# The last normalisation of a two-block network: two of its eight output tiles are weighted by ScalarE and multiplied on GpSimd instead of VectorE

### What does this kernel compute?

```
def rms_norm_2(x, g, eps=RMS_EPS):
    xf = x.astype(jnp.float32)
    y = xf * lax.rsqrt(jnp.mean(xf * xf, axis=-1, keepdims=True) + eps)
    return (y * g.astype(jnp.float32)).astype(x.dtype)
...
        x = h + 0.5 * swiglu(rms_norm_2(h, ffn2_norm[l]), ffn2_gate[l], ffn2_up[l], ffn2_down[l])
    return rms_norm_2(x, final_norm)
```

### What does the change do?

Three edits go together. ScalarE multiplies tiles 0 and 1 of x by their weight and writes them to `tmp[0]` and `tmp[1]`; these two instructions stand in its program behind the last square and ahead of the last `root`. VectorE multiplies six tiles (2 to 7) instead of eight. GpSimd waits for the factor and for each weighted tile, multiplies the two and writes tiles 0 and 1 of x. SyncE sends tiles 2 and 3 first, then 0 and 1 (behind GpSimd's second product), then the rest as before.

```
@@ act_program
             for l in range(LAYERS):
                 layer(l)
+            for j in range(2):
+                act.activation(tmp[j][:], x[:, j, :], ACT.Copy, scale=col("final", j)).then_inc(*inc("final", "final", j))
             root(6, "end")
@@ dve_program
             root("end")
             dve.wait_ge(*at("rstd", "end"))
-            for j in range(DT):
+            for j in range(2, DT):
                 dve.wait_ge(*at("x_sq", "end", j))
                 dve.scalar_tensor_tensor(x[:, j, :], x[:, j, :], col("final", j), rstd[:], ALU.mult, ALU.mult).then_inc(*inc("y", "y", j))
@@ pool_program
             for l in range(LAYERS):
                 layer(l)
+            pool.wait_ge(*at("rstd", "end"))
+            for j in range(2):
+                pool.wait_ge(*at("final", j))
+                pool.tensor_tensor(x[:, j, :], tmp[j][:], rstd[:], ALU.mult).then_inc(*inc("y_pool", "y_pool", j))
@@ sp_program
-            for j, n in ((0, 2), (2, 2), (4, 2), (6, 1), (7, 1)):
-                sp.wait_ge(*at("y", j + n - 1))
+            for j, n in ((2, 2), (0, 2), (4, 2), (6, 1), (7, 1)):
+                sp.wait_ge(*(at("y", j + n - 1) if j else at("y_pool", 1)))
                 sp.dma_start(y_out[:, j:j + n, :], x[:, j:j + n, :]).then_inc(*land(f"d_side{j}", "out", j))
```

### Where does the old version spend its time?

How to read it: one execution, slowest core, us unless ns; L and a number is a source line. 1 busy time by engine, 2 the same in 40 slices (tenths; PEclk the granted TensorE clock), 3 DMA queues, 4 the chain that set the end, 5 groups by cost and what they waited for, 6 DMA issues and landing times.

```text
span 2570.0 us, 27643 instructions
## 1 busy us (share of the span) xinstructions
PE 2528.9 (98%) x11501; PEld 2051.6 (80%) x11501; DVE 1243.8 (48%) x1771; ACT 952.4 (37%) x1297; POOL 176.1 (7%) x173
## 2 busy tenths in 40 slices
PE   8999999999999999999999999999999999999998
PEld 5678678888888888877788888888888777888886
DVE  6686666664343333356643333433333566533333
ACT  5466543342232222346432222322222355422221
POOL 1121000000001110000011100011100000011100
PEclk9999999999999999999999999999999999999999
DMA  7433123332222222322322223222223322222231
GB/s 289 143 124 127 50 82 115 131 115 98 98 99 99 99 98 101 128 83 66 98 99 98 95 92 110 98 98 99 99 99 104 118 74 83 98 94 92 96 114 66
DMA packets 41790, 267.73 MB, mean 104 GB/s; under 512 B 5593, under 2 KB 5977, under 8 KB 12098
## 3 DMA queue, kind: packets, MB, share of 16 engines
q1 hardware_dynamic: 37824, 257.44, 29.3%
q0 software_dynamic: 2592, 7.10, 0.8%
q10 hardware_dynamic: 1250, 1.42, 0.2%
HBM read 262.78 MB, written 4.21 MB: 104 GB/s over the span
## 4 chain that ended last, share of the span: by engine, by line
PE 95%; DVE 3%; issue 1%; ACT 1%; DMA 0%; SPq 0%; DVEq 0%; ACTq 0%
PE ps L413 29%; PE ps L415 29%; PE ps L414 29%; PE ps L974 1%; PE ps L696 1%; PE ps L653 1%; PE ps L713 1%; PE ps L1008 1%; PE ps L581 0%; PE ps L667 0%; PE ps L995 0%; DMA early<-ada_in 0%; PE ps L583 0%; PE ps L582 0%; DVE wlo L1673 0%
## 5 line engine op out<-in xcount | busy, mean ns | idle before, releaser
L1673 DVE TENSOR_TENSOR wlo<-raw,whi 128x2048 fp32r<-128x2048 f32 x211 | 483.6, 2292 | 1065.7 <-ACT whi L1146 1065.7
L413 PE MATMUL ps<-ahi,whi 128*128 128x512 f32 x2272 | 896.1, 394 | 1.2 <-ACT tmp L1342 0.8
L415 PE MATMUL ps<-alo,whi 128*128 128x512 f32 x2272 | 885.3, 390 | 0.0
L414 PE MATMUL ps<-ahi,wlo 128*128 128x512 f32 x2272 | 884.7, 389 | 0.0
L1146 ACT ACTIVATE whi<-raw 128x2048 fp32r<-128x2048 f32 x211 | 403.9, 1914 | 884.8 <-PE ps L415 882.6
L413 PEld LDWEIGHTS ps<-ahi,whi 128*128 128x128 f32 x2272 | 426.8, 188 | 95.2 <-issue 7.8
L415 PEld LDWEIGHTS ps<-alo,whi 128*128 128x128 f32 x2272 | 426.7, 188 | 89.9
L414 PEld LDWEIGHTS ps<-ahi,wlo 128*128 128x128 f32 x2272 | 427.1, 188 | 89.3 <-issue 2.6
L413 PE MATMUL ps<-hhi,whi 128*128 128x512 f32 x1008 | 393.1, 390 | 3.3 <-DVE hhi L2331 3.3
L414 PE MATMUL ps<-hhi,wlo 128*128 128x512 f32 x1008 | 392.2, 389 | 0.0
L415 PE MATMUL ps<-hlo,whi 128*128 128x512 f32 x880 | 342.3, 389 | 0.0
(11 more groups left out here) (393 smaller groups left out, 1724.9 us busy)
## 6 DMA issues: line engine op xcount, KB each, us to landing
raw<-wstream SPq DMA_DIRECT2D x221, 1024.0 KB, 4.8
raw<-wstream SPq DMA_DIRECT2D x24, 512.0 KB, 5.1
early<-ada_in SPq DMA_DIRECT2D x8, 1024.0 KB, 20.5
strip<-bias_strips POOLq DMA_DIRECT2D x16, 256.0 KB, 3.9
x<-x_in SPq DMA_DIRECT2D x2, 1024.0 KB, 6.8
bias_strips<-bias_by_distance POOLq DMA_DIRECT2D x1, 2048.0 KB, 16.4
y_out<-x SPq DMA_DIRECT2D x3, 512.0 KB, 2.7
bd<-lru_in ACTq DMA_DIRECT2D x2, 256.0 KB, 3.4
```

The costliest lines, as they stand in the source:

```text
L413: pe.matmul(out, wh, rhi, start=start, stop=False)
L414: pe.matmul(out, wl, rhi, start=False, stop=False)
L415: return pe.matmul(out, wh, rlo, start=False, stop=stop)
L1673: dve.tensor_tensor(lo_of(u)[:], raw[r][:], hi_of(u)[:].bitcast(F32), ALU.subtract).then_inc(*inc("lo_dve", "lo", u))
```

### What were the times without the change?

| | |
|---|---|
| median of three executions | 2569.94 us (2569.05 to 2570.11) |
| the profiled execution, its own time | 2571.31 us |
| its span in the trace | 2570.0 us |
| mean granted TensorE clock over the span | 0.998 |
| factor `rstd` written (end of line 1692) | 2561.83 us |
| first of the eight products starts | 2561.86 us |
| first output DMA issued | 2563.30 us |

### What happened to the run time?

Run time stayed within half a per cent, up by 0.14%.

The kernel after takes 2573.09 us (median of 22 runs, 2571.19 to 2574.56), the kernel before beside it 2569.03 (22 runs, 2567.42 to 2571.32). The ratio is 1.0014, with a 95% interval from 1.0008 to 1.0020: slower by 2 to 5 us, and within the 0.2% that was counted as no change. The forecast was 2572.3, between 2570.4 and 2574.4.

What follows compares the result with a forecast made beforehand. TensorE, busy for 98% of the span, was taken to bound the kernel, leaving only the tail to change. Copies +1.30, fewer VectorE products 0, GpSimd +1.07 and SyncE's order 0 gave +2.4 on 2569.94: 2572.3 us, range 2570.4 to 2574.4.

Steps and rivals of the forecast that it cites:

- The bound: End of kernel: products and sending almost equally fast; what counts is when the first pair of tiles is ready.
- the 0 to 0.16 allowed: VectorE's two products fewer: -0.16 to 0 us, taken as 0, since the sending behind the first pair is saturated.
- ScalarE's copies, +1.30: Between last square and table load: two weighted copies, uncovered, delay the load and so the factor by 1.30 us.
- GpSimd beside VectorE, +1.07: Final products: both engines go by turns, VectorE first, so the first pair is sent later and the end moves +1.07 us.
- so VectorE goes first: Start of final products: VectorE starts 0.03 us behind the factor's write, GpSimd 0.08, so VectorE takes the first turn.
- the rival put at 0.11: Final products: GpSimd goes first; end at R + 10.43 (R: factor written), +2.26, in all +3.6, 2573.5 us; chance 0.11.
- my schedule: Final products by turns, VectorE first: first pair issued at R + 2.54 (R: factor written), span end R + 9.24.
- the earlier trace rows: Places in the profile before where GpSimd and VectorE products met: the second waited, or queued ones went by turns.
- SyncE's order, 0: Output DMAs: five as before, first holding VectorE's first pair; 0 us unless GpSimd's tile 1 came later than about R + 3.9.
- the fourth rival: Final products: VectorE never lets GpSimd in, SyncE holds issues of 4 to 7; +5.1 to +5.2, 2575.1 us; chance 0.07.
- The sum: Whole change: +1.30 + 0 + 1.07 = +2.4 us, 2572.3 us on the median.

Runs made afterwards that it cites:

- the copies early: Changed kernel with the two weighted copies moved between the last two squares; ratio to before 1.0010, tail (last square's start to span end) 15.54 us.
- the table first: Changed kernel with the logarithm/exponential table set loaded ahead of the last square, copies still behind it; ratio to before 1.0009, tail 15.46 us.
- the plain product: Changed kernel, copies of four tiles between the last two squares, VectorE's tiles 2 and 3 multiplied without weight per partition; tail 14.41 us, no ratio.
- the factor in PSUM: Changed kernel, copies between the last two squares, ScalarE copying the factor to PSUM for VectorE to read; tail 14.14 us, no ratio.
- the copies alone: Kernel before plus the two weighted copies behind the last square, read by nothing; ratio to before 1.0005, tail 14.78 us.
- GpSimd second: Changed kernel, copies between the last two squares, GpSimd waiting for VectorE's first product instead of the factor; tail 14.92 us, no ratio.

### Why was the prediction right, point by point?

- **The bound.** Right. The sending is saturated in every run whose first pair came late (1.00 busy from first packet to last with the copies early, the table first, the plain product and the factor in PSUM). With VectorE's 1.35 us gone the stretch of the transfers is 0.13 shorter (5.35 in place of 5.48), inside the 0 to 0.16 allowed.
- **ScalarE's copies, +1.30.** Right, with all of it on the chain; measured +1.23 in the change, and the same with the copies alone. The next instruction starts 0.54 us behind the square's start, not 0.60.
- **GpSimd beside VectorE, +1.07.** The mechanism is right, the turns and the lengths of a waiting product (1.12 and 0.55 against 1.14 and 0.60). The step that failed is "so VectorE goes first". Its lead was there (0.04 us), but GpSimd had the first turn, which is the rival put at 0.11: its +2.26 were +2.00 (the steps up to the first pair came out 0.16 shorter, the sending and what follows it 0.10). With a plain product in VectorE's place the same lead did win, and the tail was 14.41, 0.2 under the 13.55 + 1.07 of my schedule.
- **The rule of the Trainium skill** (page "SBUF — State Buffer", section "Who interferes with whom"), that two SBUF inputs on VectorE are what excludes GpSimd, holds here in both directions: 1853 ns with the factor in SBUF, 744 with it in PSUM. That the one that begins first holds the other off holds for the earlier trace rows, for GpSimd second and for the plain product, and not for the change, nor for the rows shown below, if "begins" is the start that the trace shows.
- **SyncE's order, 0.** Right in the change; in the run with GpSimd second it cost a gap, as the fourth rival said it would for late tiles.
- **The sum.** 2.4 forecast, 3.23 in the tail. The medians differ by 4.06, and their interval holds both. That the time lies only 0.8 us from the forecast 2572.3 is in part luck: the forecast starts from 2569.94, the median of three executions, and 22 give 2569.03. This 0.9 too much covers part of what the change cost beyond +2.4 (0.8 by the tail, 1.7 by the medians).

The trace of the kernel before already showed the form losing, and the prediction, which says that none of its places has exactly this operation, passed over it. In the second block VectorE has small products of the same form, two inputs in SBUF and a weight per partition; twice one of them meets GpSimd:

```profile
1169.86 1.33 DVE L2293 SCALAR_TENSOR_TENSOR stat<-stat,lsmall,stat 128x4 f32<-128x4 f32 x1
1169.89 1.28 POOL L2570 TENSOR_TENSOR W<-W,W 128x512 f32<-128x512 f32 x1 [34.04 <-ACT W L1578]
...
L2293 DVE SCALAR_TENSOR_TENSOR stat<-stat,lsmall,stat x8: 223/223/1331, 1114.2 to 2119.6; 128x4 f32<-128x4 f32 x8
```

VectorE is 0.03 us ahead and still takes 1331 ns in place of 223, while GpSimd takes its undisturbed 1.28; it is the same again at 2092.42. With other tiles than those of the change this is the same outcome, so neither `tmp` nor x is needed for it.

Why the form with a weight per partition loses the turn isn't settled. It would fit that its inputs are read later behind its start (alone it takes 0.748 us against 0.693); no run looks inside the instruction. With GpSimd second, a product of this form that began 0.16 us ahead (2561.57 against 2561.73) kept the turn, but it began while VectorE's product before it was still running.

### What carries over to other kernels?

Ask first what the relieved engine was ahead of: here eight products and the sending of eight tiles were equally fast, so a quarter of the products taken off could give back at most 0.16 us, while each of its two helpers could cost more. Work put ahead of a table load on the chain was paid in full here (1.23 us), and the same work a few lines earlier, or behind an early load, was free. And where GpSimd is to help VectorE on SBUF tiles, look for a place in the trace where both have run before, with the same form of instruction: their durations there tell whether they will run side by side or by turns, and who goes first.

### What I had not expected

A lead of 0.04 us in the trace's starts did not decide which engine went first; it went with the form of the instruction (1853 ns with a weight per partition, 693 without). And eight transfers of 256 KB took 5.6 us of busy time where five, mostly of 512 KB, took 5.3.
